# Half of the page loads issued from ScalarE's DMA queue

## What was changed

ScalarE issues the page loads of the second sequence of each pair (b = 1) on its own queue, at the same events and after the same waits; SyncE keeps those of the first (b = 0). Each of the two reads the 16 page numbers of two steps into its own registers. All 8 loads of a step still count on the same semaphore, and the waits of TensorE are unchanged.

```diff
+        def page_numbers(first, k, engine=mybir.EngineType.SP):
+            return nc.values_load_multi_w_load_instructions(ptab[0:1, first:first + k], engines=(engine,),
...
+        def page_of(k, b, j, number):
+            kt, vt = k_tile(k) + 4 * b + j, v_tile(k) + 4 * b + j
+            return pages[:, vt:kt + 1:kt - vt, :], t_in["vk_pages"][bass.ds(number, 1)].rearrange("o p (a n) -> (o p) a n", a=2)
...
 (SyncE, kv_load)
-                for b in range(2):
-                    for r in range(2):
-                        at_, page = 4 * b + 2 * half + r, numbers[8 * (k % 2) + 4 * half + 2 * b + r]
-                        kt, vt = k_tile(k) + at_, v_tile(k) + at_
-                        dma(pages[:, vt:kt + 1:kt - vt, :], t_in["vk_pages"][bass.ds(page, 1)].rearrange("o p (a n) -> (o p) a n", a=2)).then_inc(kv_loaded[k % K_RING], 16)
+                for r in range(2):
+                    dma(*page_of(k, 0, 2 * half + r, numbers[8 * (k % 2) + 4 * half + r])).then_inc(kv_loaded[k % K_RING], 16)
...
 (ScalarE)
+            numbers = []
+
+            def kv_load(k, half):
+                if k % 2 == 0 and half == 0:
+                    numbers[:] = page_numbers(8 * k, 16, mybir.EngineType.Activation)
+                if (k, half) == (0, 0):
+                    act.wait_ge(prod_done, last_in[0] + 1)
+                if (k, half) == (2, 0):
+                    act.wait_ge(smask_ready, 1)
+                if half == 0 and k >= K_RING:
+                    act.wait_ge(s_mm, n("kq", step_of(k - K_RING)))
+                if half == 0 and k >= V_RING:
+                    act.wait_ge(s_pv, n("vp", step_of(k - V_RING)))
+                for r in range(2):
+                    act.dma_start(*page_of(k, 1, 2 * half + r, numbers[8 * (k % 2) + 4 * half + 2 + r])).then_inc(kv_loaded[k % K_RING], 16)
...
-                    "ex": weights, "vt": sample_transposed, "mix": mix, "pe": embed}
+                    "kl": kv_load, "ex": weights, "vt": sample_transposed, "mix": mix, "pe": embed}
```

More of the change, by code:

```diff
@@ L645, in program @@
         unit_no = lambda b, r: 8 * b + r
+        def page_numbers(first, k, engine=mybir.EngineType.SP):
+            return nc.values_load_multi_w_load_instructions(ptab[0:1, first:first + k], engines=(engine,),
+                                                            min_val=0, max_val=NPOOL - 1,
+                                                            skip_runtime_bounds_check_because="a page table holds pages of the pool")[1]
+        def page_of(k, b, j, number):
+            kt, vt = k_tile(k) + 4 * b + j, v_tile(k) + 4 * b + j
+            return pages[:, vt:kt + 1:kt - vt, :], t_in["vk_pages"][bass.ds(number, 1)].rearrange("o p (a n) -> (o p) a n", a=2)
         block = ctx.enter_context(nc.Block())
@@ L661, in load @@
                 dma(raw[l % 2][:, :, :], src).then_inc(loaded[l % 2], 16)
[L663 to L666, removed]
             def begin():
```

## The program it belongs to

```python
def decoder_layer(x, ...):
    x = x + 0.5 * swiglu(rms_norm(x, g_ffn1), w1_gate, w1_up, w1_down)
    mixed, state = mixer(rms_norm(x, g_mix) @ w_in)      # prompt_mixer or sample_mixer
    x = x + mixed @ w_out
    x = x + 0.5 * swiglu(rms_norm(x, g_ffn2), w2_gate, w2_up, w2_down)
    return x + sigmoid(rms_norm(x, g_ple) @ w_ple_gate) * (pe @ w_ple_proj), state

def sample_mixer(z, conv_w, cache_k, cache_v, cache_idx_k, conv_buf, page_table):
    ...
    ik_past = cache_idx_k[page_table].reshape(db, past, IDX_DIM)
    idx, valid = indexer_select(iq, iw, concat([ik_past, ik]), qpos, topk)
    phys, off = page_table[bidx, idx // PAGE_SIZE], idx % PAGE_SIZE
    k_sel, v_sel = (where(idx < past, cache[phys, off], new[...]) for cache, new in ((cache_k, k), (cache_v, v)))
    attn = gqa_attend(q, k_sel, v_sel, valid)            # softmax over the selected keys
    ...
```

## The kernel as it stood

| | |
|---|---|
| time, median of 3 runs | 2548.33 us |
| the profiled execution: time, span | 2545.71 us, 2543.8 us |
| busy: PE, DVE, ACT, POOL | 2376.5 us (93%), 1233.6 us (48%), 1101.2 us (43%), 912.9 us (36%) |
| share of the chain that ended last: PE, SPq (SyncE's issues), SPq L748, DMA | 67%, 4%, 3%, 2% |
| page loads (L748) | 256, 128.0 KB each, 2.7 us from issue to landing |
| queue q1 (SyncE's), queue q10 (ScalarE's) | 247.02 MB, 3.72 MB |

### Its profile

The page is one execution under the profiler, slowest core; times in us unless marked ns, Lnnn a source line. Parts: engine busy times, 40 slices in busy tenths (PEclk is TensorE's granted clock), DMA queues, the critical chain, the costliest instruction groups (busy, mean ns, idle before and its releaser), DMA issues.

```text
span 2543.8 us, 39759 instructions
## 1 busy us (share of the span) xinstructions
PE 2376.5 (93%) x14790; PEld 2080.4 (82%) x14790; DVE 1233.6 (48%) x3083; ACT 1101.2 (43%) x1860; POOL 912.9 (36%) x449
## 2 busy tenths in 40 slices
PE   6999999999998888889999998889999999999998
PEld 6999999868876666667876897788899988888887
DVE  4332323535776665544556677674433423322344
ACT  4222222643543444456454645765652323322432
POOL 5334333413442222212543422123224545544441
PEclk9999999999999999989999999999999999999999
DMA  5333332432324666111421211111113222322222
GB/s 175 100 121 107 100 112 84 139 135 75 125 100 144 188 177 185 53 51 55 158 85 67 93 67 50 51 51 67 67 59 108 91 92 93 107 100 95 96 83 79
DMA packets 157123, 253.29 MB, mean 100 GB/s; under 512 B 15105, under 2 KB 101378, under 8 KB 156930
## 3 DMA queue, kind: packets, MB, share of 16 engines
q1 hardware_dynamic: 154240, 247.02, 29.0%
q10 hardware_dynamic: 2690, 3.72, 0.4%
HBM read 240.34 MB, written 18.73 MB: 102 GB/s over the span
## 4 chain that ended last, share of the span: by engine, by line
PE 67%; DVE 12%; ACT 7%; issue 5%; SPq 4%; DMA 2%; POOL 2%; DVEq 1%; ACTq 0%
PE ps L1590 20%; PE ps L1592 20%; PE ps L1591 20%; SPq L748 3%; PE ps L1807 1%; PE ps L1789 1%; ACT w_hi L865 1%; POOL d_lo L791 1%; DMA raw<-in_w_gu 1%; POOL w_lo L791 1%; ACT tb L938 1%; DVE ps L1127 1%; DVE s_hits L1405 1%; DVE xnb_f L1110 1%; PE ps L1856 1%
## 5 line engine op out<-in xcount | busy, mean ns | idle before, releaser
L791 POOL TENSOR_TENSOR w_lo<-raw,w_hi 128x1024 fp32r<-128x1024 f32 x250 | 600.9, 2405 | 1059.1 <-ACT w_hi L865 1059.0
L1590 PE MATMUL ps<-xna_hi,w_hi 128*128 128x288 f32 x2000 | 602.3, 301 | 14.4 <-DVE xna_lo L1115 4.8
L1591 PE MATMUL ps<-xna_lo,w_hi 128*128 128x288 f32 x2000 | 594.7, 297 | 0.0
L1592 PE MATMUL ps<-xna_hi,w_lo 128*128 128x288 f32 x2000 | 594.4, 297 | 0.0
L1590 PEld LDWEIGHTS ps<-xna_hi,w_hi 128*128 128x128 f32 x2000 | 381.2, 191 | 27.3 <-issue 11.8
L1590 PE MATMUL ps<-xnb_hi,w_hi 128*128 128x512 f32 x1000 | 402.9, 403 | 0.0
L1592 PE MATMUL ps<-xnb_hi,w_lo 128*128 128x512 f32 x1000 | 393.2, 393 | 0.0
L1591 PE MATMUL ps<-xnb_lo,w_hi 128*128 128x512 f32 x1000 | 392.8, 393 | 0.0
L1591 PEld LDWEIGHTS ps<-xna_lo,w_hi 128*128 128x128 f32 x2000 | 380.9, 190 | 0.3
L1592 PEld LDWEIGHTS ps<-xna_hi,w_lo 128*128 128x128 f32 x2000 | 380.6, 190 | 0.0
L791 POOL TENSOR_TENSOR d_lo<-raw,d_hi 128x1024 fp32r<-128x1024 f32 x90 | 218.1, 2424 | 443.8 <-ACT d_hi L865 443.8
(11 more groups left out here) (317 smaller groups left out, 3496.3 us busy)
## 6 DMA issues: line engine op xcount, KB each, us to landing
raw<-in_w_gu SPq DMA_DIRECT2D x176, 512.0 KB, 3.5
raw<-in_w_d SPq DMA_DIRECT2D x88, 512.0 KB, 3.5
raw<-in_w_ring SPq DMA_DIRECT2D x74, 512.0 KB, 3.5
pages<-in_vk_pages SPq DMA_DIRECT2D x256, 128.0 KB, 2.7
idx_flat<-in_idx_pages SPq DMA_DIRECT2D x256, 32.0 KB, 2.3
idxp<-idx_flat SPq DMA_DIRECT2D x8, 1024.0 KB, 5.8
x_spill<-xa SPq DMA_DIRECT2D x4, 576.0 KB, 9.0
xa<-x_spill SPq DMA_DIRECT2D x4, 576.0 KB, 5.0
```

The costliest lines, as they stand in the source:

```text
L791: g_.tensor_tensor(lo[slot][:, :, :], raw[l % 2][:, :, :], hi[slot][:, :, :].bitcast(f32), ALU.subtract).then_inc(lo_done, 1)
L1590: mm(out, shi, mhi, start=first, stop=False)
L1591: mm(out, shi, mlo, start=False, stop=False)
L1592: return mm(out, slo, mhi, start=False, stop=last)
```

## Expected

SyncE's issuing of all page loads was taken to hold up TensorE in the sample attention. Some 20 us gained, 6 us returned: 2548.3 - 14 = 2534 us, range 2519 to 2556 us at 8 in 10.

## On the chip

The edit saved 0.88% of the run time.

The kernel takes 2527.53 us (median of 4 runs, 2522.77 to 2529.07) against 2549.93 us before, measured beside it: a ratio of 0.9912 with a 95% interval of 0.9891 to 0.9934, so 22.4 us or 0.9% faster.

What follows compares the result with a forecast made beforehand.

Steps and rivals of the forecast that it cites:

- What bounds the stage: Sample group's attention, about 782 to 1022 us: TensorE mostly lacks pages (26.6 us), late because SyncE issues all loads.
- The step of TensorE: Sample attention: TensorE needs about 6.6 us a step (212.02 / 32), against 5.7 to 6.9 us for SyncE's eight loads.
- The gain: TensorE's wait for page loads before the logits matmul: most of the 26.6 us goes, some 20 us.
- The return: Sample attention: 6 us come back as TensorE's waits for ScalarE, 85 to 93% occupied, its copies behind the issues.
- The price of an issue on ScalarE: ScalarE's some 120 added issues cost 85 to 103 us at SyncE's price, 0.71 to 0.86 us each, not higher.
- The way to the slower side: Full ScalarE delivers 32 transposed weights about 1.2 us late each: 38 us against 26.6 gained, 2560 us; slower: 0.16.
- That the gain reaches the end: After the sample stage: TensorE's order of work is fixed, so what the stage saves should reach the kernel's end.

## Review

### Why the prediction was right in direction and short in size

**Main cause.** The page loads came late because one queue spent 543 ns on each of 8 issues a step of the sample group's attention (the stage below, from 782 us to its last values matmul), with weight loads in between whose waits held the pages up. The change splits the issues over two queues. TensorE's wait for pages in the stage fell from 26.6 to 5.0 us, the stage ended 23.1 us earlier, and the kernel went from 2549.93 to 2527.53 us. That it is the issue time, and not the bytes, was shown on one queue by kernels whose attention results are left out. The same 128 KB pages in 128 rows of 1024 bytes, which puts keys and values mixed into the tiles, took 333 ns an issue and the kernel 2522.02 us, while half of the bytes in 256 rows kept 543 ns and 2544.42 us.

**What bounds the stage: right, but only half told.** The prediction said that SyncE issues without a break and cannot catch up after a stall. It gave the stalls no weight of their own, and they have one: when the weight loads, which wait for GpSimd's low parts, were put behind the next pages in SyncE's order, the wait for pages fell to 12.9 us and the kernel took 2534.98 us. Less of either, of the stalls or of the issues on one queue, shrinks the loss. After the change SyncE even waits longer for GpSimd up to its last page (59.9 us against 29.5), and the loss is nearly gone. The step of TensorE, put at 6.6 us, was read from a stretch that ends before the stage's last matmuls; up to these it is 7.0 us (224.02 / 32).

**The gain: right in the wait, and one part was left out.** Some 20 of the 26.6 us were to go; 21.6 went. Besides, the stage's 1420 matmuls took 3.2 us less (220.78 us in place of 224.02), at a mean granted clock of 0.99 in place of 0.98, which the prediction did not count.

**The return: mis-sized, and this is the step that failed.** 6 us were to come back as waits of TensorE for ScalarE, because ScalarE's 94.72 us of arithmetic and 85 to 103 us of issues were added to an occupancy of 85 to 93%. TensorE's wait for ScalarE's copies of the transposes went from 0.3 to 1.2 us, 0.9 us in place of 6. With ScalarE's loads left out altogether it is 1.2 us as well, so not even the 0.9 us are the issues' doing. The trace shows why the two must not simply be added: much of an issue lies beside ScalarE's arithmetic. From the timeline of ScalarE after (start, us, what):

```profile
833.18 0.60 ACT L1063 ACTIVATE PTs<-ps 128x512 f32<-128x512 f32 x1 [3.33 <-PE ps L1856]
833.32 0.55 ACTq L1057 DMA_DIRECT2D pages<-in_vk_pages  x1
833.67 0.29 ACT L1040 ACTIVATE s_fade<-s_nb 128x1 f32<-128x1 f32 x1
833.86 0.71 ACT L1041 ACTIVATE Sa<-Sa,s_nb 128x512 f32<-128x512 f32 x1
834.03 0.55 ACTq L1057 DMA_DIRECT2D pages<-in_vk_pages  x1
```

The first issue runs from 833.32 to 833.87 us while the copy ends and the next activation starts at 833.67. Not every issue is free for ScalarE. Its waits after, from 782 to 1011 us (who waited for whom, us in total, times, longest us; "issue" is time in which it waited for nothing that the profile shows):

```profile
ACT PTs L1063 <- PE ps L1856: 62.5, 20, 8.2
...
ACT w_hi L867 <- issue: 9.0, 6, 2.5
ACT L912 <- issue: 7.1, 4, 3.7
ACT PTs L1063 <- issue: 4.3, 2, 2.7
...
ACT L1041 <- issue: 2.9, 1, 2.9
```

The 23.3 us of "issue" are about a third of its 120 issues (66 us at 554 ns); with its loads left out there are none. They came out of time in which ScalarE waits for TensorE anyway (for the transposes 62.5 us, against 78.3 with its loads left out), and TensorE did not feel them. So the stage's 23.1 us are 19.8 us less idle time of TensorE and 3.2 us of shorter matmuls; the kernel gained 22.4 us where 14 were forecast.

**The price of an issue on ScalarE: right.** It was put at SyncE's price; it is 554 ns against 543. But ScalarE's starting loads of 370 and 522 ns, from which the prediction took that it should not be higher, were no ground for it: they are loads of other shapes, and the time of an issue goes with the shape.

**The way to the slower side: real, but not here.** ScalarE, full of issues, was to deliver the transposes late. With four issues a step it does not. With all eight on ScalarE it does: TensorE waited 15.3 us for ScalarE's results besides 11.4 us for pages, as much in all as for pages and copies before (26.9 us), and the kernel took 2559.95 us, 0.5% slower than before. In its profiled execution the stage's end came 7.1 us later, which is its matmuls: 230.53 us at a mean granted clock of 0.96.

**That the gain reaches the end: right.** The runs gained 22.4 us of the stage's 23.1. The one pair of traces shows 16.8, as the matmuls behind the stage were busy for 1423.61 us at a mean granted clock of 0.97 after and 1416.69 us at 0.98 before.

**More transfer at once is not what two queues brought.** A load took longer to land after the change, 3.5 us in place of 2.7. The Trainium skill, "DMA: Bandwidth & Descriptors", section "Issuing engines are not separate DMA queues", says that loads started by several engines run on the same 16 DMA engines and that only the initiating engine's time is saved. The runs agree: one queue with issues of 333 ns did as well (2522.02 us) as two with 543 and 554 ns (2527.53 us). The same section calls that time usually small beside the transfer. An issue of 543 ns is small beside 2.7 us to landing, but the loads overlap and the issues of one queue do not: 8 of them took 5.69 us of a step of 7.0 us, before any weight load or stall.

### What to carry to other kernels

When many small loads feed a stage, multiply the time from one issue to the next (0.71 us here, for an issue of 543 ns) by the issues a step, and compare it with the step: a queue that is nearly full cannot make up for any wait ahead of it in its order. Look first for a shape of the load whose issue is shorter, and measure it; then for a second queue with idle time. An engine's DMA issues and its arithmetic should not be summed into one occupancy before the trace has shown how far they exclude each other, but past some number of issues its results do come late, so split rather than move. And when an engine's waits shrink, compare the granted clock too: the work that is left may get shorter.

### What the runs showed of the hardware

- Among the page loads the time of an issue went with the rows and not with the bytes: 543 ns for 256 rows of 512 or of 256 bytes, 333 ns for 128 rows of 512 or of 1024 bytes. The weight loads, 512 KB in 128 rows of 4 KB, took a median of 328 ns. Rows alone do not set it: in the kernel before, the stores of the result, 512 rows of 1152 bytes, took 372 ns an issue, and copies of index pages within device memory, 64 rows of 512 bytes, took 494 ns. What in the shape sets it stays open. The Trainium skill, "DMA: Bandwidth & Descriptors", section "Anatomy of one DMA — SWDGE (gpsimd) path", has the generation of descriptors, for loads that GpSimd issues, as a small and variable part of a load's fixed cost, many of them passing before it shows; for SyncE's page loads here the step from 128 to 256 rows cost 210 ns.
- ScalarE's issues of 554 ns ran partly beside its activations: of some 66 us of issues in the stage, 23.3 us showed as ScalarE standing still, and none as a wait of TensorE. With twice as many, 66.6 us showed, and TensorE waited 15.3 us for ScalarE's results.
- TensorE's waits for pages went with a lower clock. In the four kernels that waited 11 us or more for pages, the stage's mean granted clock was 0.96 to 0.98 and its some 1420 matmuls were busy for 224.0 to 230.5 us; in the four others it was 0.99, and they were busy for 219.5 to 220.8 us. In the kernel before, four logits matmuls behind a wait of 4.07 us for a page, at 921 us, took 1.97 us, the next four 1.07 us; from 918 to 934 us the mean granted clock was 0.79, between its levels of 1.2 and 2.4 GHz. That the waits lowered the clock is read from this order and was not tested.
- With two queues issuing at once each page landed later (3.5 us in place of 2.7). That this kept up the last 5.0 us of the wait for pages is not shown: with long rows on one queue a page landed after 2.7 us, and 5.7 us of waits stayed.
